# First row of x and its weight columns as separate transfers; the weight queue waits later for stored blocks and mLSTM states

## What was changed

The first row of x and the weight columns for it come by transfers of their own; ACT makes the high halves of that row's share first; PE runs the products of high weights of the first two pieces without waiting for their low halves. In the mixers, the SP queue loads more weight pieces before it waits for a stored block beyond block 16 and for the mLSTM states of each head; one more piece stands ahead of the step `C_rk`; the multiplication of the eight RWKV states by the decays moves behind the gated output. In front of the feed-forward products 14 idle products of 320 columns become 7 of 512. DVE adds the first row of x2 before it scales the second. At the end rows 10 and 11 of y are one addition, stored by the SP queue. Semaphores of three mixer steps are merged under other names (left out below).

```diff
--- before.py
+++ after.py
@@ -353,7 +353,7 @@
 
         def stored(sp, block):
 
-            part[sp](2 * block + 5 + AFTER)
+            part[sp](2 * block + (7 if block > 16 else 5) + AFTER)
             for b in range(4):
                 n = len(range(b, block + 1, 4))
                 if n:
...
@@ -531,7 +531,7 @@
             pe.wait_ge(S("C_kk_sq"), 1)
             for h in hs:
                 single(K("ones2"), c_rk[:, h, :], "C_kk_sum", h)
-            fill("C_rk", 6)
+            fill("C_rk", 7)
             pe.wait_ge(S("C_rk"), 1)
             for h in hs:
                 single(K("ones2"), c_rk[:, h, :], "C_rk_sum", h)
...
@@ -779,8 +779,7 @@
                     stored(sp, ZB["gd"])
                     sp.dma_start(c_gd, zD[ZB["gd"]][0:96, :]).then_inc(S("C_gd_in"), 16)
                 after("D_Cp", h)
-                if h == 3:
-                    part[sp](at[("D_Cp", h)] + AFTER + 3)
+                part[sp](at[("D_Cp", h)] + AFTER + (3 if h == 3 else 2))
                 was_read(sp, "D_Cs", h, 0)
                 was_read(sp, "D_Cs", h, 1)
                 sp.dma_start(a["mCs"][:, h], d_C).then_inc(S("D_out"), 16)
...
@@ -790,6 +789,7 @@
                 sp.wait_ge(S("D_Cp"), h + 1)
                 sp.dma_start(a["mCp"][:, h], e_vtok[:, 0, 0:P]).then_inc(S("D_out"), 16)
                 if h < 3:
+                    part[sp](at[("D_Cp", h)] + AFTER + 3)
                     sp.wait_ge(S("D_out"), 32 * (h + 1))
                     sp.dma_start(d_C, a["ml_C"][:, h + 1]).then_inc(S("D_C_in"), 16)
 
...
@@ -1022,7 +1022,7 @@
                 link(tt(b_q[:, 0:2, :], src[:, 0:2, :], src[:, 2:4, :], ALU.add)); sync()
                 put(tt(b_q[:, 0, :], b_q[:, 0, :], b_q[:, 1, :], ALU.add), "B_added", n)
 
-            upto(dve, "B_in")
+            upto(dve, "B_in", 2)
             dve.wait_ge(S("B_gelu"), 1)
             added_tiles(b_v, 1)
             full(dve, "B_sum")
...
@@ -1351,9 +1351,7 @@
                         states = banks_m[:, 512 * plan[("C_Ss", h)][0]:512 * plan[("C_Ss", h)][0] + 1024]
                         states = states.rearrange("p (i c) -> p i c", i=2)[:, :, 0:256].rearrange("p i (b e) -> p i b e", b=4)
                         old = c_Ss[:, h, :, :].rearrange("p (i b) e -> p i b e", i=2)
-                        put(tt(old, old, states, ALU.add), *use("C_Ss", h))
-                        tt(c_Ss[:, h, :, :], c_Ss[:, h, :, :], bc(c_wend[:, h, 4:], 2, HD), ALU.mult).then_inc(S("C_Ss_made"), 1)
-                    dve.wait_ge(S("C_Ss_made"), 4)
+                        tt(old, old, states, ALU.add).then_inc(read("C_Ss", h), 1)
 
             for h in range(4):
                 full(dve, "C_mean", h)
...
@@ -1377,6 +1375,9 @@
             for h in range(4):
                 was_read(dve, "C_gate", h)
             halves(8, c_t, 3 * C4)
+            for h in range(4):
+                was_read(dve, "C_Ss", h)
+                tt(c_Ss[:, h, :, :], c_Ss[:, h, :, :], bc(c_wend[:, h, 4:], 2, HD), ALU.mult).then_inc(S("C_Ss_made"), 1)
             sync()
             v.nop().then_inc(S("small_done"), 1)
 
...
@@ -1404,8 +1405,8 @@
 
             return x.unsqueeze(1).broadcast_to([P, n, T])
 
-        Y_ROWS = ((0, 4), (4, 4), (8, 2), (10, 1), (11, 1))
-        X_PARTS = ((0, 2), (2, 4), (4, 6), (6, 8), (8, 12), (12, 16))
+        Y_ROWS = ((0, 4), (4, 4), (8, 2), (10, 2))
+        X_PARTS = ((1, 2), (2, 4), (4, 6), (6, 8), (8, 12), (12, 16))
 
         def first_tiles(p):
 
...
@@ -1554,18 +1555,29 @@
                 pe.wait_ge(S(f"evac{b}"), 1)
             pe.wait_ge(S("dve_order"), 1)
             idle_products(small[:, 0:P], small[:, 0:T], M[3], 9)
-            pe.wait_ge(S("w_hi_made"), 1)
-            pe.wait_ge(S("x_hi_made"), 2)
-            for tile in first_tiles(0):
-                first_product(w_hi[:, 0], x_hi, tile, start=tile[0] == 0)
-            pe.wait_ge(S("x_lo_made"), 2)
-            for tile in first_tiles(0):
-                first_product(w_hi[:, 0], x_lo, tile)
+            for row in range(2):
+                if row == 1:
+                    pe.wait_ge(S("w_hi_made"), 1)
+                pe.wait_ge(S("x_hi_made"), row + 1)
+                for tile in first_tiles(0)[4 * row:4 * row + 4]:
+                    first_product(w_hi[:, 0], x_hi, tile, start=tile[0] == 0)
+                pe.wait_ge(S("x_lo_made"), row + 1)
+                for tile in first_tiles(0)[4 * row:4 * row + 4]:
+                    first_product(w_hi[:, 0], x_lo, tile)
             pe.wait_ge(S("w_lo_made"), RING + 1)
             for tile in first_tiles(0):
                 mm = first_product(w_lo[:, 0], x_hi, tile)
             mm.then_inc(S("w_used"), 1)
-            for p in range(1, 8):
+            pe.wait_ge(S("w_hi_made"), 2)
+            for tile in first_tiles(1):
+                pe.wait_ge(S("x_lo_made"), tile[0] + 1)
+                first_product(w_hi[:, 1], x_hi, tile)
+                first_product(w_hi[:, 1], x_lo, tile)
+            pe.wait_ge(S("w_lo_made"), RING + 2)
+            for tile in first_tiles(1):
+                mm = first_product(w_lo[:, 1], x_hi, tile)
+            mm.then_inc(S("w_used"), 1)
+            for p in range(2, 8):
                 pe.wait_ge(S("w_lo_made"), p + (RING + 1))
                 for tile in first_tiles(p):
                     pe.wait_ge(S("x_lo_made"), tile[0] + 1)
...
@@ -1632,7 +1644,8 @@
                     for b in range(4):
                         pe.wait_ge(S(f"evac{b}"), use_ff[0][b] + 1)
                     pe.wait_ge(S("w_lo_made"), FF0 + (RING + 1))
-                    idle_products(w_hi[:, 0, 0:P], w_hi[:, 0, 0:T], G[3], 14)
+                    for n in range(7):
+                        pe.matmul(G[3], w_hi[:, 0, P * (n % 4):P * (n % 4) + P], w_hi[:, 0, 0:512], start=True, stop=True)
                     for p in range(8):
                         pe.wait_ge(S("w_lo_made"), FF0 + p + (RING + 1))
                         tiles = first_tiles(p)
...
@@ -1682,6 +1695,7 @@
             def one(ap):
                 return ap.rearrange("a p n -> (a p) n")
 
+            sp.dma_start(xin[:, 0:1, :], a["x"][:, 0:1, :]).then_inc(S("x_first_in"), 16)
             sp.dma_start(vec[:, :], a["vec"]).then_inc(S("vec_in"), 16)
             def first_load(p):
                 src, n = first_source(p)
...
@@ -1755,10 +1769,10 @@
                         c0 = sum(OUT_TILES[:q % 3]) * P
                         load(i * 12 + (FF0 + h * (FFIN + FFOUT) + FFIN + q), q,
                              one(a["w_fo"][bass.ds(i * 4 + (h * KD + q // 3), 1), :, c0:c0 + OUT_TILES[q % 3] * P]))
-            for n, k in enumerate((12, 14)):
-                sp.wait_ge(S("y_more"), n + 1)
+            for k, made, n in ((12, "y_more", 1), (10, "y_made", 4), (14, "y_more", 2)):
+                sp.wait_ge(S(made), n)
                 sp.dma_start(rows4(a["y"], k, 2), rows4(xres, k, 2)).then_inc(S("y_more_out"), 16)
-            sp.wait_ge(S("y_more_out"), 32)
+            sp.wait_ge(S("y_more_out"), 48)
 
         @block.scalar
         def _(act):
...
@@ -1809,7 +1823,9 @@
                                      bias=V("eps6")).then_inc(S("norm_std"), 1)
 
             src, n = first_source(0)
-            act.dma_start(w_raw[:, 0, :].rearrange("p (b n) -> p b n", b=n), src).then_inc(S("w_raw_in0"), 16)
+            first_raw, first_hi = [w[:, 0, :].rearrange("p (b n) -> p b n", b=n) for w in (w_raw, w_hi)]
+            act.dma_start(first_raw[:, :, 0:P], src[:, :, 0:P]).then_inc(S("w_first_in"), 16)
+            act.dma_start(first_raw[:, :, P:2 * P], src[:, :, P:2 * P]).then_inc(S("w_raw_in0"), 16)
             act.wait_ge(S("dve_order"), 1)
             nc.scalar.activation(ev[:, 0, 0:1], small[:, 0:1], ACT.Copy)
             act.wait_ge(S("vec_in"), 16)
...
@@ -1827,7 +1843,16 @@
             def first_square(j):
                 nc.scalar.activation(xsq[:, 2 * j:2 * j + 2, :], xin[:, 2 * j:2 * j + 2, :], ACT.Square).then_inc(S("x_sq"), 1)
 
-            for j in range(5):
+            act.wait_ge(S("w_first_in"), 16)
+            nc.scalar.activation(first_hi[:, :, 0:P], first_raw[:, :, 0:P], ACT.Copy)
+            act.wait_ge(S("x_first_in"), 16)
+            nc.scalar.activation(x_hi[:, 0, :], xin[:, 0, :], ACT.Copy, scale=V("g_pre", 0)).then_inc(S("x_hi_made"), 1)
+            act.wait_ge(S("w_raw_in0"), 16)
+            act.wait_ge(S("w_used"), 1)
+            nc.scalar.activation(first_hi[:, :, P:2 * P], first_raw[:, :, P:2 * P], ACT.Copy).then_inc(S("w_hi_made"), 1)
+            act.wait_ge(S("x_in0"), 16)
+            nc.scalar.activation(x_hi[:, 1, :], xin[:, 1, :], ACT.Copy, scale=V("g_pre", 1)).then_inc(S("x_hi_made"), 1)
+            for j in range(1, 5):
                 first_high(j)
                 first_split(j)
                 if j == 2:
...
@@ -2009,11 +2034,11 @@
             row_scaled(KD - 1)
             act.wait_ge(S("norm_total"), NORM_TOTAL["ff"] + 2)
```

(37 more changed lines are left out.)

## The program it belongs to

```python
hn = _rmsnorm(x, p['norm_pre_mix'])
z = jnp.einsum('btd,dp->btp', hn, p['w_in'])
y_a, y_b = _rglru_branch(...), _gmlp_branch(...)
y_c, y_d = _rwkv7_branch(...), _mlstm_branch(...)   # states of fixed size go in and come out
br = jnp.einsum('btnc,ncd->btnd', jnp.stack([y_a, y_b, y_c, y_d], axis=2), p['w_branch'])
merged = jnp.sum(jax.nn.sigmoid(z_gate) * br, axis=2)
x = x + _rmsnorm(jnp.einsum('btd,de->bte', merged, p['w_out']), p['norm_post_mix'])
gu = jnp.einsum('btd,df->btf', _rmsnorm(x, p['norm_pre_ffn']), p['w_ff_in'])
g, u = jnp.split(gu, 2, axis=-1)
ff = jnp.einsum('btf,fd->btd', jax.nn.silu(g) * u, p['w_ff_out'])
x = x + _rmsnorm(ff, p['norm_post_ffn'])
```

## Baseline

| what | value |
|---|---|
| median of 3 runs | 2102.74 us |
| the profiled execution, its own time | 2105.23 us |
| its span in the profile | 2103.4 us |
| mean granted TensorE clock | 0.992 |
| PE busy | 2071.4 us (98%) |
| POOL busy | 1451.3 us (69%) |
| ACT busy | 763.9 us (36%) |
| DVE busy | 726.7 us (35%) |
| DMA, mean over the span | 161 GB/s |

### Its profile

The page is one execution under the profiler, slowest core; times in us unless marked ns, Lnnn a source line. Parts: engine busy times, 40 slices in busy tenths (PEclk is TensorE's granted clock), DMA queues, the critical chain, the costliest instruction groups (busy, mean ns, idle before and its releaser), DMA issues.

```text
span 2103.4 us, 39776 instructions
## 1 busy us (share of the span) xinstructions
PE 2071.4 (98%) x15873; PEld 2031.6 (97%) x15873; DVE 726.7 (35%) x1124; ACT 763.9 (36%) x938; POOL 1451.3 (69%) x1104
## 2 busy tenths in 40 slices
PE   9999999999999999999999999999999999999997
PEld 8999999899999999899999999999999999999997
DVE  5668545578432222647511711111000111111112
ACT  5354243344422222333333633333233333333332
POOL 7776656469765554579876677777777777777775
PEclk9999999999999999999999999999999999999999
DMA  7656544555544443378654445444545445454552
GB/s 252 206 169 201 187 153 160 177 189 172 155 148 133 130 123 116 120 238 265 206 187 142 132 148 154 145 150 144 153 150 153 150 149 149 144 156 141 150 151 98
DMA packets 123871, 338.90 MB, mean 161 GB/s; under 512 B 14948, under 2 KB 50900, under 8 KB 123384
## 3 DMA queue, kind: packets, MB, share of 16 engines
q1 hardware_dynamic: 106128, 315.40, 48.9%
q10 hardware_dynamic: 17640, 22.03, 2.9%
HBM read 313.50 MB, written 23.89 MB: 160 GB/s over the span
## 4 chain that ended last, share of the span: by engine, by line
PE 55%; POOL 24%; issue 20%; POOLq 0%; DVE 0%; DVEq 0%; ACT 0%
POOL w_lo L1464 24%; PE banks_g L1495 16%; PE banks_g L1493 16%; PE banks_g L1494 16%; PE banks_g L1615 1%; PE banks_g L1616 1%; PE banks_m L1616 1%; PE banks_m L1615 1%; PE banks_g L1617 1%; PE banks_m L1617 1%; PE banks_g L1647 0%; PE banks_g L1644 0%; PE banks_g L1643 0%; PE banks_m L1495 0%; PE banks_m L1493 0%
## 5 line engine op out<-in xcount | busy, mean ns | idle before, releaser
L1464 POOL TENSOR_TENSOR w_lo<-w_raw,w_hi 128x512 fp32r<-128x512 f32 (+1 forms) x1096 | 1445.0, 1343 | 631.7 <-ACT w_hi L1895 308.0
L1493 PE MATMUL banks_g<-x_hi,w_hi 128*128 128x320 f32 x3168 | 995.7, 314 | 2.9 <-POOL w_lo L1464 2.6
L1495 PE MATMUL banks_g<-x_hi,w_lo 128*128 128x320 f32 x3168 | 983.4, 310 | 0.0
L1494 PE MATMUL banks_g<-x_lo,w_hi 128*128 128x320 f32 x3168 | 983.3, 310 | 0.0
L1493 PEld LDWEIGHTS banks_g<-x_hi,w_hi 128*128 128x128 f32 x3168 | 598.8, 189 | 11.1 <-issue 5.3
L1494 PEld LDWEIGHTS banks_g<-x_lo,w_hi 128*128 128x128 f32 x3168 | 599.0, 189 | 1.6
L1495 PEld LDWEIGHTS banks_g<-x_hi,w_lo 128*128 128x128 f32 x3168 | 598.9, 189 | 0.0
L1895 ACT ACTIVATE w_hi<-w_raw 128x1024 fp32r<-128x1024 f32 x196 | 206.0, 1057 | 475.8 <-PE banks_g L1495 397.9
L1787 ACT ACTIVATE w_hi<-w_raw 128x1024 fp32r<-128x1024 f32 (+1 forms) x240 | 249.6, 1040 | 239.8 <-PE banks_g L1495 239.1
L1495 PE MATMUL banks_g<-a_hi,w_lo 128*128 128x320 f32 x704 | 217.4, 309 | 0.0
L1493 PE MATMUL banks_g<-a_hi,w_hi 128*128 128x320 f32 x704 | 217.4, 309 | 0.0
(11 more groups left out here) (372 smaller groups left out, 1820.3 us busy)
## 6 DMA issues: line engine op xcount, KB each, us to landing
w_raw<-in_w_f SPq DMA_DIRECT2D x211, 512.0 KB, 4.0
w_raw<-in_w_fi SPq DMA_DIRECT2D x176, 512.0 KB, 3.7
w_raw<-in_w_fo SPq DMA_DIRECT2D x64, 512.0 KB, 3.5
front_scratch<-ev ACTq DMA_DIRECT2D x106, 160.0 KB, 2.9
w_raw<-in_w_br SPq DMA_DIRECT2D x32, 512.0 KB, 4.7
w_raw<-in_w_o SPq DMA_DIRECT2D x32, 512.0 KB, 3.7
arena<-front_scratch SPq DMA_DIRECT2D x25, 640.0 KB, 5.8
w_raw<-in_w_fo SPq DMA_DIRECT2D x32, 384.0 KB, 3.1
```

The source lines that it names most:

```text
L1464: low = nc.gpsimd.tensor_tensor(w_lo[:, q % RING, c0:c1], w_raw[:, q % RING, c0:c1], w_hi[:, q % RING, c0:c1].bitcast(F32), ALU.subtract)
L1493: pe.matmul(out, wh, hi[:, k0 + k, :], start=first and k == 0, stop=False)
L1494: pe.matmul(out, wh, lo[:, k0 + k, :], start=False, stop=False)
L1495: mm = pe.matmul(out, wl, hi[:, k0 + k, :], start=False, stop=last and k == tiles - 1)
```

## Forecast, written ahead of the run

The prediction took PE to bound the kernel, busy for 2071.4 of 2103.4 us. Its terms, 1.5 + 1.3 + 1.0 + 0.8 + 0.5 + 0.4 = 5.5 us, took 2102.7 to 2097.2 us, range 2091 to 2103 us.

## On the chip

Faster: a run takes 0.55% less time than it did.

The changed kernel takes 2091.99 us (median of 5 runs, 2090.78 to 2092.63) against 2102.74 us before, a ratio of 0.9945 with a 95% interval of 0.9934 to 0.9957: 10.75 us, or 0.5%, faster. The prediction was 2097.2 us, in a range of 2091 to 2103 us, with "within 0.3%" as its likeliest class; the time lies inside the range, near its lower end, and in the class "faster by over 0.3%". The spread of the runs shrank too: 16 later runs of the kernel before lie between 2098.48 and 2106.16 us.

The account below looks back on a forecast made before the run.

Parts of the forecast that it names:

- Weight queue: In the mixers: half of PE's 2.6 us wait for an ordinary piece's weights, 1.3 us, plus 1 us of clock loss back.
- Start: At the kernel's start: PE's 1.54 us wait for the second piece's low half goes, 1.5 us; warm-up still sets first product.
- Moved decays: Before the RWKV state products: most of PE's 1.3 us of waits goes once the decays are moved away, 0.8 us.
- First row of x2 and fewer idle products: Before the feed-forward products: x2's first row one DVE operation earlier and 20% fewer idle-product columns, 0.5 us.
- End: At the stores of y: one store fewer on ACT, the last two in the SP queue, an estimated 0.4 us.
- The way to slower: At the mLSTM heads: state loaded behind further pieces, three heads each waiting 3.5 us, giving 2107.7 us; chance of slower 0.06.

## Review

### Why the prediction was right in direction and too small in its main term

The main cause of the outcome is the order of the one SP queue. It carries weight pieces and the mixers' transfers, and it used to stand at a mixer's wait with too few pieces sent ahead. The two changes that send more pieces first gain 8.9 us when made alone (2093.13 us); all the rest of the change without them gains nothing (2102.16 us, ratio 1.0002, 0.9992 to 1.0012). What the rest adds when the queue is changed too, 1.1 us by the medians (2093.13 to 2091.99 us), is less than the runs can tell from nothing.

- *Weight queue: 1.3 us for half of one pause of 2.6 us, plus 1 us for the clock.* This term of the sum, 2.3 us, was mis-sized, and it is the step that failed: the medians put it at 8.9 us (the two queue changes added to the kernel before) to 10.2 us (the two taken out of the changed kernel). The mechanism was right. Three things were missed. First, the pause of 2.6 us came from this queue whole, not by half: the queue had stood from 235.0 to 247.1 us, the DMA engines were idle for about 6 us of that, and the piece then landed 8.5 us after its issue, behind the loads of the mixer. Second, 3.9 us more lay in a row that named another releaser: PE waited for copies by ACT at the mLSTM heads, and ahead of them, in its own program order, ACT had sat for a weight piece, 11.7 us at the third head and 9.0 us at the fourth. Third, a pause can be paid twice. The one at 259.3 us was followed by 3.4 us at half clock, in which PE did 13 products; the changed kernel did 25 in the same 3.4 us at full clock, so about 1.7 us are lost. The Trainium skill ("TensorE: Matmul & The Clock Gate", Terms) puts the penalty at the throttled time multiplied by one minus the share of clock pulses that pass. By that rule it is half of the 3.4 us, and the trace agrees.

  The record of the granted clock has eight such stretches between 100 and 1200 us in the profile before and four in the one after; 4 x 1.7 = 6.8 us is nearly all of the 7.4 us by which PE's busy time fell between these two. Only two of the stretches that went, at 262.0 and 378.1 us, stood right behind a pause that the queue had made. And over all runs the clock's part is smaller. The span times one minus its mean granted clock is the time lost to the clock: on average 14.7 us in the 16 runs of the kernel before, 12.6 us in the four with the queue changes alone, 11.7 us in the five of the changed kernel. What is left of the span is 2085.4, 2078.6 and 2078.3 us. So of some 9 us that the queue changes gain, about 7 lie outside the clock, in waiting, and about 2 in the clock. This is an estimate, as each run's clock is recorded to 0.001 (2 us).

- *Start: 1.5 us, by the wait before the second piece.* That the warm-up, not the data, sets the first real product was right: with its data there over 2 us earlier (the high half of the first row ready near 6.0 us) it began at 8.76 instead of 8.88 us. The term was too large. The first block of the input product is stored 0.83 us earlier (at 42.26 us), and 0.46 us earlier in the kernel with all but the queue changed. Part of the wait comes back as 0.28 and 0.21 us before the fifth and the sixth piece: the fifth piece's transfer landed at 19.86 us, against 19.56 before, and ACT and POOL could not start on it sooner. Nor was the 1.54 us a fixed size: in the kernel with the queue changes alone, whose start is that of the kernel before, the warm-up took 8.07 us instead of 6.84, and the wait was 0.15 us, as the second piece began at 14.19 us instead of 14.34.

- *Moved decays: 0.8 us.* The waits at the RWKV state products went from 1.3 to 0.4 us, as forecast; with the queue changes alone they stay at 1.3 us.

- *First row of x2 and fewer idle products: 0.5 us.* From the issue of the last stored block to the last product it took 1165.2 us before and 1165.1 us with everything changed but the queue, 1165.9 us with the queue changes alone and 1165.6 us with everything changed. These parts are worth 0.1 to 0.3 us there.

- *End: 0.4 us.* From the first store's issue to the end of the span it took 8.9 us before (2094.47 to 2103.4) and 8.8 after (2080.50 to 2089.3), so 0.1 us. One issue less on ACT was one more on the SP queue, whose issues now last 5.65 us instead of 3.46.

- *Not in the sum:* the other parts also make new waits. The transposes of gMLP wait 2.7 us where the kernel before had 1.8 us at an earlier mixer step, and the RWKV stretch has a second pause of 1.8 us. The sum also put nothing on the extra piece ahead of the step `C_rk`. PE's wait for that step, 1.3 us before and with the queue changes alone, is gone in every kernel that has the piece; no run tells whether the second RWKV pause came with it. With the queue as before, new and old waits cancel: PE's waits add up to 18.9 us in the profile before and 18.3 us in that of the kernel with the rest changed, and the medians are 2102.07 and 2102.16 us.

- *The way to slower,* a later load of the next head's state holding PE, did not come: no wait for it is among PE's waits, and the reload went out at 362.7 us instead of 366.9.

What stays open: some half-clock stretches stand behind no pause of PE longer than 0.15 us in the 10 us ahead of them (before, near 300, 344 and 835 us; after, near 337 and 825 us), and no run tells what sets them off. Nor does every pause of TensorE have one behind it: of the two long ones at the mLSTM heads before, 1.79 and 1.70 us, only the first had. Which of the other parts makes the new waits in gMLP and RWKV was not tried either.

### What to carry to other kernels

When one in-order queue carries both the steady stream and a side task's transfers, read its own timeline: look for a stretch in which it issues nothing while the DMA engines stand idle. Here the wait it produced showed up over 10 us later, under the name of whatever engine handled the late piece. Follow a releaser one step further back on its own engine before pricing a wait, and count the half-clock stretches behind pauses of TensorE apart from the pauses, over several runs, as one profile can overstate them. Here the parts that shortened other waits added up to nothing by themselves, as new waits came with them.

### What was not expected of the hardware

A weight piece of 512 KB, 4.0 us from issue to landing at the median of the input product's pieces, took 8.5 us when three mixer loads of 640 KB each had gone out on the same queue in the 2.5 us before it. The Trainium skill ("DMA: Bandwidth & Descriptors", Two DMAs through the same engine are not ordered) says that within one queue of one DMA engine descriptors start in order; the trace fits that, though what it gives here is landings and not starts: the three loads issued ahead of the piece took 4.3, 7.2 and 7.7 us from issue to landing, each later than the one before it, and the piece came last.

A pause of 2.6 us was followed at once by 3.4 us at half clock, and one of 1.1 us, in the kernel with the wait for stored blocks put back, was not. The runs of the changed kernel also lie closer together: five spread over 1.9 us, 16 of the kernel before over 7.7 us.
